# Delta rule: query and key norm moved into its projection, first tiles by quarters, third branch's head reordered

## Chip, cores and metric

One NeuronCore of one Trainium2 chip runs the whole program. The metric is device time in microseconds for one execution; lower is better. TensorE is PE, its weight load PEld, VectorE DVE, ScalarE ACT, GpSimd POOL, SyncE SP.

## What is computed

One transformer layer for a prompt of 1024 tokens and 8 sample tokens (T = 1032): a matmul with `w_in`, three branches (sparse attention, a gated delta rule, a gated linear scan), a merge, a mixture of experts and norms. The change touches the start of the second and of the third branch. Cut from the reference:

```python
u, new_buf = _short_conv(qkv_raw, conv_buf, conv_w)      # 4 taps, then silu
q, k, v = _split(u, (DN_HEADS * DN_DK, DN_HEADS * DN_DK, DN_HEADS * DN_DV))
q = _l2norm(q.reshape(B, L, DN_HEADS, DN_DK)) * DN_DK ** -0.5
k = _l2norm(k.reshape(B, L, DN_HEADS, DN_DK))
...
o, s_new = _gated_delta(q, k, v, beta, g, s0)
return _gated_rmsnorm(o, gate_raw, norm_w), new_buf, s_new
```

## The kernel before

The features of a tile lie on the 128 partitions, the 1032 tokens in the free dimension. Weights and inputs of a projection are split into two fp32r parts, high and low, and each product is three matmuls (lines 173 to 175, `product`). A tile of 128 output features is 3 thirds of 344 tokens x 8 blocks of the inner dimension x 3 = 72 matmuls.

`Tokens` (lines 135 to 168) brings the layer's input in four quarters: `load` issues four DMAs (line 152), `take_high` rounds on ACT (157), `take_low` subtracts on DVE (165).

`project` (178) runs a projection. POOL splits the weights of a tile (217, 219) into one of two buffers, which it may do once the tile before the previous one is done on PE. PE runs the tile into three of six PSUM banks, for which the copy of the tile before the previous one must be through (`z_copied`). ACT copies (255). It is called for the attention's 10 tiles, with `opening` (no staging of its own), and for the delta rule's 16 tiles, name `dnp`: 4 queries, 4 keys, 4 values, 4 gates. There PE first waits for all four quarters (`x.wait`, 167). For the first 12 tiles DVE then runs the convolution (1163 to 1171), after which ACT takes the silu (1177). ACT's order is fixed: copy of a tile, silu of that tile, copy of the next. The gate tiles go through one silu (261). Ahead of its first copy ACT also runs `decays.scalar` (1203 to 1215), which goes back and forth with `decays.vector` on DVE (1217 to 1233), queued there behind `take_low`.

`deltanet` (1846) then calls `inverse_norm` (1075): for each of the 8 query and key tiles POOL squares (1093), PE sums over the partitions with a matrix of ones in fp32 (1108), ACT takes the logarithm (1119) and the exponential with -0.5 (1125), DVE multiplies (1859). `decays.turn`, `exponential` and `take` (1235 to 1259) run in that block too. Then `deltanet_prompt` (1262) begins, whose first DMAs (1317, 1318) its PE waits for at 1331.

`hgrn2` (1864) is the third branch. Its block begins with the norm of the delta rule's output, four heads `d`: ACT squares (2104), PE sums (2047), ACT logarithm (2108), ACT exponential (2111), DVE multiplies (2242), POOL multiplies with the gate (1954). On PE all four sums stand ahead of the first two tiles of the new projection (`whole`, 2004); all use banks 2 and 3, so each waits for the logarithm before. On ACT the logarithms stand behind the four roundings. Then comes `forget(0)` (2128 to 2134) behind the fourth normed head, the copies of the second tile (2120), and the levels, which POOL begins at 1967 after it has split tile 3.

Of the kernel before, what the change touches and what calls it, by code (L numbers as in the profile page):

```python
# [22 lines left out]
P = 128  # L23
# [154 lines left out]
def project(c, name, wt, ntiles, dst, x, stage=None, gates=0, conv=None, opening=None, decays=None, gate=None):  # L178
# [10 lines left out]
    assert ntiles % 2 == 0  # L189
    with nc.sbuf_tensor(f"{name}_w", [P, 2, KT, P], F32) as wb, nc.sbuf_tensor(f"{name}_w2", [P, 2, 2, KT, P], FR) as w2, \  # L190
            nc.Block() as block:
        @block.sync
        def _(sp):
            if opening:
                opening.sync(sp)
            if decays:
                decays.sync(sp)
            with sp.Fori(0, ntiles // 2) as i:
                for j in range(2):
                    sp.wait_ge(w_split, 2 * i + j + 1)  # L200
                    sp.dma_start(wb[:, j], wt[2 * i + j]).then_inc(w_here[j], 16)
            if opening:
                opening.written(sp)

        @block.gpsimd
        def _(pool):
# [5 lines left out]
            with pool.Fori(0, ntiles // 2) as i:  # L212
                for j in range(2):
                    pool.wait_ge(w_here[j], 16 * i + 16)
                    pool.wait_ge(z_ready, 2 * i + j + 1)
                    pool.sem_inc(w_going, 1)
                    pool.tensor_copy(w2[:, j, 0], wb[:, j]).then_inc(w_high, 1)
                    pool.wait_ge(w_high, 2 * i + j + 1)
                    pool.tensor_tensor(w2[:, j, 1], wb[:, j], w2[:, j, 0], ALU.subtract).then_inc(w_split, 1)
# [3 lines left out]
        @block.tensor  # L223
        def _(pe):
            pe.sem_inc(z_ready, 2)
            if stage is not None:
                x.wait(pe)
            if opening:
                opening.tensor(pe)
            with pe.Fori(0, ntiles // 2) as i:  # L230
                for j in range(2):
                    pe.wait_ge(w_split, 2 * i + j + 3)
                    pe.wait_ge(z_copied, 2 * i + j + 1)
                    for n in range(NW):
                        out, tk = ps[:, 3 * j + n, 0:W], slice(n * W, (n + 1) * W)
                        for k in range(KT):
                            mm = product(pe, out, w2[:, j], x, k, tk, k == 0, k == KT - 1)
                    mm.then_inc(z_ready, 1)

        @block.scalar  # L240
        def _(act):
# [4 lines left out]
            if stage is not None:  # L246
                x.load(act, stage)
# [4 lines left out]
            with act.Fori(0, (ntiles - gates) // 2) as i:  # L252
                for j in range(2):
                    act.wait_ge(z_ready, 2 * i + j + 3)
                    act.activation(dst[:, 2 * i + j, :].rearrange("p (n w) -> p n w", n=NW),
                                   ps[:, 3 * j:3 * j + NW, 0:W], ACT.Copy).then_inc(z_copied, 1)
                    if conv:
                        conv.silu(act, i, j)
            for m in range(ntiles - gates, ntiles):
                act.wait_ge(z_ready, m + 3)  # L260
                act.activation(gate[:, m - ntiles + gates, :].rearrange("p (n w) -> p n w", n=NW),
                               ps[:, 3 * (m % 2):3 * (m % 2) + NW, 0:W], ACT.Silu).then_inc(z_copied, 1)

        @block.vector
        def _(dve):
# [6 lines left out]
            if conv:  # L272
                conv.vector(dve, z_copied)
# [801 lines left out]
def inverse_norm(c, name, x, ntiles, mean, post, load=None, after=None, decays=None, sync=None):  # L1075


    nc, ps = c.nc, c.ps
    s = Semaphores(c, name)
    with nc.sbuf_tensor(f"{name}_sq", [P, 2, T], F32) as sq, nc.sbuf_tensor(f"{name}_r", [P, H4, T], F32) as rr, nc.Block() as block:  # L1080
        @block.sync
        def _(sp):
            if load:
                load(sp).then_inc(s["in"], 16)
            if sync:
                sync(sp)

        @block.gpsimd
        def _(pool):
            for m in range(ntiles):  # L1090
                if m >= 2:
                    pool.wait_ge(s["ss"], m - 1)
                pool.tensor_tensor(sq[:, m % 2], x[:, m], x[:, m], ALU.mult).then_inc(s["sq"], 1)
            if after:
                for m in range(ntiles):
                    pool.wait_ge(s["done"], m + 1)
                    after(pool, m)

        @block.tensor
        def _(pe):  # L1100
            if decays:
                decays.turn(pe)
            for m in range(ntiles):
                pe.wait_ge(s["sq"], m + 1)
                if m >= 2:
                    pe.wait_ge(s["ln"], m - 1)
                for n in range(NW):
                    mm = pe.matmul(ps[:, 3 * (m % 2) + n, 0:W], c.ones[:], sq[:, m % 2, n * W:(n + 1) * W], start=True, stop=True)
                mm.then_inc(s["ss"], 1)

        @block.scalar
        def _(act):

            for m0 in range(0, ntiles, H4):
                for m in range(m0, m0 + H4):
                    act.wait_ge(s["ss"], m + 1)
                    if m >= H4:
                        act.wait_ge(s["done"], m - H4 + 1)
# [2433 lines left out]
```

## Time and profile before

| what | us |
|---|---|
| median of 3 runs (lowest, highest) | 2734.68 (2732.07, 2740.47) |
| the profiled execution, its own time | 2732.5 |
| its span | 2730.8 |
| busy PE, DVE, ACT, POOL | 2399.2, 1264.2, 1037.9, 699.9 |
| delta rule: first DMA to first matmul | 612.5 to 634.0 |
| delta rule: projection on PE | 634.0 to 816.9 |
| between projection and first chunk on PE | 816.9 to 857.2 |
| third branch: first DMA to first level's difference on POOL | 1052.5 to 1112.6 |

The profiled execution is 1.7 us longer than its span and 2.2 us shorter than the median. The stages follow each other with barriers, so a stage that ends earlier moves all that is behind it. A stage's own time is set by the engine that the others wait for in it; the busy shares of the whole span don't tell which that is.

### The profile page before, as it was taken

To read this page: it belongs to the slowest core of one execution; us is meant where nothing else is said; L and a number is where in the kernel's file an instruction comes from. 1 tells how busy PE (TensorE), PEld (TensorE's weight loads), DVE (VectorE), ACT (ScalarE), POOL (GpSimd) and SP (SyncE) were. 2 spreads that over 40 slices of the span, in tenths; PEclk is the share of its full clock that TensorE was granted. 3 is DMA by queue.
4 is the path that set the end of the run, shared out by engine and by line. 5 is a ranking of instruction groups with operands and counts; after the bars stand their busy time and mean duration, and the time that the engine had idled before them with its cause. 6 is when DMAs were issued, how large, how long until landed. Compare 5 with 4: busy or idle time off the path is not lost. (4 is left out here: it accounts for less than half of the span.)

```text
span 2730.8 us, 44109 instructions
## 1 busy us (share of the span) xinstructions
PE 2399.2 (88%) x17523; PEld 1991.4 (73%) x17523; DVE 1264.2 (46%) x2229; ACT 1037.9 (38%) x1472; POOL 699.9 (26%) x529
## 2 busy tenths in 40 slices
PE   8989799987996995888869999998989969999980
PEld 7967456667994884877758999997557747777770
DVE  1033356645524753643333221211455148888866
ACT  1000167664214333455441221210112247777754
POOL 2231045533323221643411122220004401011003
PEclk9989779998997997999979899999998989999995
DMA  4353710003100003100021131112121069999976
GB/s 136 92 159 118 159 68 2 1 4 116 46 25 6 2 2 130 63 25 32 9 97 62 43 128 46 46 46 86 47 93 72 1 253 370 392 394 394 402 292 256
DMA packets 86059, 321.80 MB, mean 118 GB/s; under 512 B 14638, under 2 KB 35774, under 8 KB 65974
## 3 DMA queue, kind: packets, MB, share of 16 engines
q1 hardware_dynamic: 64550, 265.94, 27.0%
q10 hardware_dynamic: 12752, 28.14, 3.1%
q0 software_dynamic: 8608, 25.65, 2.6%
q8 instruction: 104, 1.70, 0.3%
q14 instruction: 45, 0.36, 0.0%
HBM read 281.14 MB, written 42.74 MB: 119 GB/s over the span
## 5 line engine op out<-in xcount | busy, mean ns | idle before, releaser
L2990 DVE TENSOR_TENSOR ex_low<-ex_raw,ex_high 128x2048 fp32r<-128x2048 f32 x138 | 308.7, 2285 | 23.7 <-ACT ex_high L2986 23.1
L2986 ACT ACTIVATE ex_high<-ex_raw 128x2048 fp32r<-128x2048 f32 x138 | 256.3, 1910 | 23.3 <-ACT o L3180 15.4
L173 PE MATMUL ps<-hx_high,hx_w 128*128 128x344 f32 x576 | 190.1, 330 | 3.2 <-PEq L1757 3.2
L174 PE MATMUL ps<-hx_high,hx_w 128*128 128x344 f32 x576 | 187.7, 326 | 0.0
L175 PE MATMUL ps<-hx_low,hx_w 128*128 128x344 f32 x576 | 187.3, 325 | 0.0
L1036 POOL TENSOR_SCALAR np_z<-np_z,np_sm 128x640 f32<-128x640 f32 (+12 forms) x128 | 125.5, 1005 | 231.5 <-DVE np_sm L1002 231.5
L3001 PE MATMUL ps<-ex_high,ex_xh 128*128 128x512 f32 x368 | 150.4, 409 | 8.3 <-DVE ex_xl L3224 8.3
L3002 PE MATMUL ps<-ex_high,ex_xl 128*128 128x512 f32 x368 | 147.1, 400 | 0.0
L3003 PE MATMUL ps<-ex_low,ex_xh 128*128 128x512 f32 x368 | 147.0, 399 | 0.0
L173 PE MATMUL ps<-cv_high,dnp_w 128*128 128x344 f32 x384 | 123.6, 322 | 23.6 <-DVE cv_low L165 23.6
L3082 POOL DMA_INDIRECT o<-scratch_s_x,ex_row x23 | 41.0, 1782 | 387.5 <-DMA ex_row<-scratch_s_row 376.8
L173 PE MATMUL ps<-hx_high,hg_w 128*128 128x344 f32 x384 | 133.4, 347 | 1.7 <-ACT hg_z L2120 1.7
L983 DVE CUSTOM_DVE_ANT_0 np_z<-ps,np_near 128x512 f32<-128x512 f32 (+7 forms) x224 | 96.9, 465 | 79.6 <-PE ps L910 79.5
L174 PE MATMUL ps<-hx_high,hg_w 128*128 128x344 f32 x384 | 126.4, 329 | 0.0
L175 PE MATMUL ps<-hx_low,hg_w 128*128 128x344 f32 x384 | 126.1, 329 | 0.0
L1046 ACT ACTIVATE np_z<-np_z,np_sm 128x640 f32<-128x640 f32 (+15 forms) x192 | 112.2, 587 | 31.6 <-DVE np_sm L992 31.6
L174 PE MATMUL ps<-cv_high,dnp_w 128*128 128x344 f32 x384 | 123.2, 321 | 0.0
L175 PE MATMUL ps<-cv_low,dnp_w 128*128 128x344 f32 x384 | 123.1, 321 | 0.0
L2617 PE MATMUL ps<-mo_w,mT 128*128 128x512 f32 x256 | 113.7, 601 | 9.2 <-DMA mo_w<-in_w_out 9.0
L2507 DVE TENSOR_TENSOR mg_tmp<-mg_sg,ps 128x1032 f32<-128x1032 f32 x16 | 19.7, 1229 | 218.8 <-PE ps L2414 218.8
L173 PEld LDWEIGHTS ps<-hx_high,hx_w 128*128 128x128 f32 x576 | 111.6, 194 | 10.4 <-issue 10.1
L2398 POOL TENSOR_TENSOR hx_w<-hx_raw,hx_w 128x1536 fp32r<-128x1536 f32 x16 | 70.1, 4380 | 183.2 <-ACT hx_w L2456 177.9
(593 smaller groups left out, 6068.9 us busy)
## 6 DMA issues: line engine op xcount, KB each, us to landing
ex_raw<-in_w_eg SPq DMA_DIRECT2D x46, 1024.0 KB, 7.1
ex_raw<-in_w_eu SPq DMA_DIRECT2D x46, 1024.0 KB, 9.3
ex_raw<-in_w_ed SPq DMA_DIRECT2D x46, 1024.0 KB, 9.7
hx_raw<-in_w_mb SPq DMA_DIRECT2D x16, 768.0 KB, 4.4
scratch_s_rows<-o ACTq DMA_DIRECT2D x23, 512.0 KB, 8.6
dnp_w<-in_w_dn SPq DMA_DIRECT2D x16, 512.0 KB, 3.4
hg_raw<-in_w_hg SPq DMA_DIRECT2D x16, 512.0 KB, 3.4
ns_pg<-in_cache ACTq DMA_DIRECT2D x32, 192.0 KB, 2.6
```

The costliest lines, as they stand in the source:

```text
L173: pe.matmul(out, w[:, 0, k, :], x.high[:, k, tokens], start=first, stop=False)
L174: pe.matmul(out, w[:, 1, k, :], x.high[:, k, tokens], start=False, stop=False)
L175: return pe.matmul(out, w[:, 0, k, :], x.low[:, k, tokens], start=False, stop=final)
L983: o = dve.tensor_tensor_reduce(z[:, n % SLOTS, g, to:to + w], ps[:, (2 * k + g) % RING, col:col + w], t, 1.0, NEG, ALU.add, ALU.max, mx[:, ...
L1036: o = pool.tensor_scalar(zz, zz, sm[:, n % SLOTS, x:x + 1], None, ALU.mult)
L1046: o = act.activation(zz, zz, ACT.Exp, bias=sm[:, n % SLOTS, 12 + x:13 + x], accum_out=sm[:, n % SLOTS, 18 + x:19 + x])
L2617: mm = pe.matmul(ps[0:r, 2 * (t % 2) + n, :], mT[:, k, t * BLK:t * BLK + r], w[:, k, n * 512:(n + 1) * 512], start=(k == 0), stop=(k == KT ...
L2986: act.activation(self.high[:, q], self.raw[:, q], ACT.Copy).then_inc(self.high_done[q], 1)
L2990: eng.tensor_tensor(self.low[:, q], self.raw[:, q], self.high[:, q], ALU.subtract).then_inc(self.low_done[q], 1)
L3001: pe.matmul(out, xh, wh, start=first, stop=False)
L3002: pe.matmul(out, xl, wh, start=False, stop=False)
L3003: return pe.matmul(out, xh, wl, start=False, stop=final)
```

## The change

In `project` SP now issues, without a wait, the weights of tile 0, then (delta rule alone) the four quarters of the input, which ACT issued before, then the weights of tile 1, then the DMA of the decays. PE runs tile 0 quarter by quarter where the input is staged here, tile 1 as written out code, and the rest in loops.

`inverse_norm` is gone. `KeyNorm` takes its place: with projection tile m + 8, query or key tile m is squared on POOL ahead of the weight split, summed on PE behind the tile, and goes through logarithm and exponential on ACT between copy and silu; DVE multiplies behind the convolution of tile m + 8. It covers 1024 tokens; the 8 sample tokens of all tiles are done together in `finish`, a short block that also holds the decays' last part. The scratch tiles lie in `c.o01`, the sums in banks 6 and 7. Squares wait for the silu of tile m and for the sums of tile m - 2, and for the first two tiles for `begin_sums`, an increment that PE makes behind its loop over tiles 2 to 7.

In `hgrn2` SP issues the input's quarters behind the first weight tile; the squares move from ACT to DVE, ahead of `take_low`; the four sums use banks 0, 2, 4 and 0; and PE runs two sums, two thirds of tile 0 by quarters, two sums, and the rest. ACT runs two logarithms, two copies, two logarithms, four exponentials.

```diff
 # project: sync
+            sp.dma_start(wb[:, 0], wt[0]).then_inc(w_here[0], 16)
+            if stage is not None:
+                x.load(sp, stage)
+            sp.dma_start(wb[:, 1], wt[1]).then_inc(w_here[1], 16)
             if decays:
                 decays.sync(sp)
-            with sp.Fori(0, ntiles // 2) as i:
+            with sp.Fori(1, ntiles // 2) as i:
 # project: gpsimd
+            with pool.Fori(0, plain // 2) as i:
                 for j in range(2):
+                    split(i, j)
+            if norm:
+                with pool.Fori(plain // 2, ntiles // 2) as i:
+                    for j in range(2):
+                        norm.squares(pool, conv, 2 * i + j - plain, j)
+                        split(i, j)
 # project: tensor
             pe.sem_inc(z_ready, 2)
-            if stage is not None:
-                x.wait(pe)
...
+            pe.wait_ge(w_split, 3)
+            pe.wait_ge(z_copied, 1)
+            if stage is None:
+                whole(0)
+            else:
+                for q, ks in x.pieces():
+                    pe.wait_ge(x.s["low"], q + 1)
+                    for n in range(NW):
+                        for k in range(ks.start, ks.stop):
+                            mm = product(pe, ps[:, n, 0:W], w2[:, 0], x, k, third(n), k == 0, k == KT - 1)
+                mm.then_inc(z_ready, 1)
+            pe.wait_ge(w_split, 4)
+            pe.wait_ge(z_copied, 2)
+            whole(1)
...
+            with pe.Fori(1, plain // 2) as i:
                 for j in range(2):
+                    tile(i, j)
+            if norm:
+                norm.begin_sums(pe)
+                with pe.Fori(plain // 2, ntiles // 2) as i:
+                    for j in range(2):
+                        tile(i, j)
+                        norm.sums(pe, 2 * i + j - plain, j)
 # project: scalar
-                x.load(act, stage)
                 x.take_high(act, stage)
...
+            if norm:
+                norm.begin_roots(act)
+                with act.Fori(plain // 2, (ntiles - gates) // 2) as i:
+                    for j in range(2):
+                        copy(i, j)
+                        norm.root(act, 2 * i + j - plain, j)
                         conv.silu(act, i, j)
             for m in range(ntiles - gates, ntiles):
...
+                if norm:
+                    norm.root(act, m - plain, m % 2)
+class KeyNorm:
+    def squares(self, pool, conv, m, j):
+        zm = self.z[:, m, :]
+        pool.wait_ge(conv.s["silu"], m + 3)
+        pool.wait_ge(self.s["ss"], m + 1)
+        pool.tensor_tensor(self.few[:, m, :], zm[:, TP:T], zm[:, TP:T], ALU.mult)
+        pool.tensor_tensor(self.sq[:, j], zm[:, 0:TP], zm[:, 0:TP], ALU.mult).then_inc(self.s["sq"], 1)
+    def begin_sums(self, pe):
+        pe.sem_inc(self.s["ss"], 2)
+    def sums(self, pe, m, j):
+        pe.wait_ge(self.s["sq"], m + 1)
+        pe.wait_ge(self.s["ln"], m + 1)
+        for n in range(2):
+            mm = pe.matmul(self.c.ps[:, self.SUMS + n, :], self.c.ones[:], self.sq[:, j, n * 512:(n + 1) * 512], start=True, stop=True)
+        mm.then_inc(self.s["ss"], 1)
+    def root(self, act, m, j):
+        s, r = self.s, self.r[:, j]
+        act.wait_ge(s["ss"], m + 3)
+        act.wait_ge(s["scaled"], m + 1)
+        act.activation(r.rearrange("p (n w) -> p n w", n=2), self.c.ps[:, self.SUMS:self.SUMS + 2, :], ACT.Ln, bias=self.c.eps[:]).then_inc(s["ln"], 1)
+        act.wait_ge(s["ln"], m + 2)
+        act.activation(r, r, ACT.Exp, scale=-0.5).then_inc(s["r"], 1)
+    def scale(self, dve, m, j, by):
+        zm = self.z[:, m, :]
+        dve.wait_ge(self.s["r"], m + 1)
+        dve.scalar_tensor_tensor(zm[:, 0:TP], zm[:, 0:TP], by, self.r[:, j], ALU.mult, ALU.mult).then_inc(self.s["scaled"], 1)
+    def finish(self, decays):
...
 # hgrn2: tensor
-                for t in range(2):
-                    for n in range(NW):
-                        whole(t, n)
+                sums(0)
+                sums(1)
+                as_it_comes()
+                sums(2)
+                sums(3)
+                whole(0, 2)
+                for n in range(NW):
+                    whole(1, n)
+                pe.wait_ge(s["dln"], H4)
 # hgrn2: scalar
+                x.take_high(act, stage)
+                logarithm(0)
+                logarithm(1)
+                copy(0, 0)
+                copy(0, 1)
+                logarithm(2)
+                logarithm(3)
+                for d in range(H4):
+                    act.wait_ge(s["dln"], d + 1)
+                    act.activation(rd[d], rd[d], ACT.Exp, scale=-0.5).then_inc(s["dr"], 1)
+                copy(0, 2)
+                act.wait_ge(s["dnormed"], H4)
+                forget(0)
 # hgrn2: vector
+                for d in range(H4):
+                    dve.tensor_tensor(rd[d], od[:, d, 0:TP], od[:, d, 0:TP], ALU.mult).then_inc(s["dsq"], 1)
                 x.take_low(dve, stage)
```

## Rows read from the trace of the kernel before

**Rows 1.** Windows: stretch, its length, busy us of the engines, granted clock, DMA.
```profile
core 0: us, PE busy (x) PEld busy (x) DVE busy (x) ACT busy (x) POOL busy (x), PEclk, DMA share, GB/s
615.00:625.00 10.00, 0.00 (x0) 0.00 (x0) 3.75 (x2) 3.85 (x2) 1.83 (x2) 0.50 1.01 420
634.00:637.00 3.00, 2.96 (x10) 2.97 (x11) 2.74 (x3) 0.00 (x0) 1.93 (x1) 0.51 0.00 0
637.00:817.00 180.00, 179.95 (x1143) 179.66 (x1142) 85.16 (x117) 51.46 (x48) 48.96 (x29) 1.00 0.12 39
839.00:845.00 6.00, 5.84 (x10) 3.54 (x11) 1.23 (x2) 2.15 (x3) 0.00 (x0) 0.50 0.00 0
1052.00:1083.00 31.00, 11.57 (x14) 3.89 (x15) 13.20 (x6) 16.21 (x12) 10.14 (x4) 0.61 0.72 275
```

**Rows 2.** Waits of PE: who for whom, us in total, times, longest.
```profile
PE ps L173 <- DVE cv_low L165: 23.6, 1, 23.6
PE ps L2047 <- ACT hg_Gs L2108: 14.4, 2, 13.1
PE ps L1331 <- DMA dp_lo<-in_lo: 11.4, 1, 11.4
PE ps L1108 <- ACT l_r L1119: 5.0, 1, 5.0
```

**Rows 3.** Timeline of ACT, start of the delta rule: start, us, line, op, [idle before].
```profile
627.87 1.92 ACT L157 ACTIVATE cv_high<-dn_z 128x2064 fp32r<-128x2064 f32 x1 [0.58 <-DMA dn_z<-in_xT]
...
649.34 1.03 ACT L255 ACTIVATE dn_z<-ps 128x1032 f32 x1
656.84 1.28 ACT L1177 ACT_TABLE_LOAD   x1 [6.47 <-DVE cv_y L1171]
658.13 1.07 ACT L1177 ACTIVATE dn_z<-cv_y 128x1032 f32 x1
```

**Rows 4.** Timeline of DVE, same stretch.
```profile
627.32 6.39 DVE L165 TENSOR_TENSOR cv_low<-dn_z,cv_high 128x2064 fp32r<-128x2064 f32 x2 [1.04 <-ACT cv_high L157]
```

**Rows 5.** Groups of ACT, 648 to 817: form and count, busy, mean ns, idle before.
```profile
L1177 ACT ACTIVATE dn_z<-cv_y 128x1032 f32 x12 | 12.8, 1068 | 48.0 <-DVE cv_y L1171 47.9
L255 ACT ACTIVATE dn_z<-ps 128x1032 f32 x12 | 12.3, 1024 | 0.1
L255 ACT ACT_TABLE_LOAD x6 | 7.7, 1283 | 4.9 <-PE ps L175 4.8
L1177 ACT ACT_TABLE_LOAD x6 | 7.7, 1283 | 41.3 <-DVE cv_y L1171 41.3
```

**Rows 6.** Timeline of POOL: one weight split (16 alike), and the first two squares.
```profile
703.79 1.04 POOL L217 CAST dnp_w<-dnp_w 128x1024 fp32r<-128x1024 f32 x1 [7.81 <-PE ps L175]
704.91 2.38 POOL L219 TENSOR_TENSOR dnp_w<-dnp_w 128x1024 fp32r<-128x1024 f32 x1
...
818.63 3.77 POOL L1093 TENSOR_TENSOR l_sq<-dn_z 128x1032 f32<-128x1032 f32 x2 [20.16 <-SPq L1080]
```

**Rows 7.** Timeline of PE: a sum over partitions between two thirds, third branch.
```profile
1195.13 1.98 PE L2012 MATMUL ps<-o,ones 128*128 128x512 f32 x4
1196.55 0.72 PE L173 MATMUL ps<-hx_high,hg_w 128*128 128x344 f32 x1
1197.11 0.31 PE L174 MATMUL ps<-hx_high,hg_w 128*128 128x344 f32 x1
```

**Rows 8.** Groups of ACT, 817 to 857.
```profile
L1119 ACT ACTIVATE l_r<-ps,eps 128x1032 f32<-128x1032 f32 x8 | 8.9, 1120 | 11.9 <-PE ps L1108 11.9
L1125 ACT ACTIVATE l_r<-l_r 128x1032 f32<-128x1032 f32 x8 | 7.8, 1048 | 0.0
L1125 ACT ACT_TABLE_LOAD x1 | 1.3, 1283 | 0.0
```

**Rows 9.** Timeline of DVE and PE, end of the norm's block and first chunk.
```profile
849.41 4.66 DVE L1859 SCALAR_TENSOR_TENSOR dn_z<-dn_z,l_r 128x1032 f32<-128x1032 f32 x4 [9.18 <-ACT l_r L1125]
...
857.21 2.07 PE L1331 MATMUL ps<-small,dn_sel 4*128 4x128 f32 x8 [11.36 <-DMA dp_lo<-in_lo]
```

**Rows 10.** Timeline of the third branch's head, ACT, PE and POOL.
```profile
1068.13 1.92 ACT L157 ACTIVATE hx_high<-hg_z 128x2064 fp32r<-128x2064 f32 x1 [0.65 <-DMA hg_z<-in_xT]
...
1086.84 2.01 ACT L2111 ACTIVATE hg_Gs<-hg_Gs 128x1024 f32<-128x1024 f32 x2
...
1104.95 0.40 PE L173 MATMUL ps<-hx_high,hg_w 128*128 128x344 f32 x1 [1.70 <-ACT hg_z L2120]
...
1109.12 1.04 POOL L1941 CAST hg_w<-hg_raw 128x1024 fp32r<-128x1024 f32 x1 [3.54 <-PE ps L175]
```

More of the change, by code:

```diff
@@ L175, in product, with project @@
     return pe.matmul(out, w[:, 0, k, :], x.low[:, k, tokens], start=False, stop=final)
-def project(c, name, wt, ntiles, dst, x, stage=None, gates=0, conv=None, opening=None, decays=None, gate=None):
+def project(c, name, wt, ntiles, dst, x, stage=None, gates=0, conv=None, opening=None, decays=None, gate=None, norm=None):
     nc, ps = c.nc, c.ps
@@ L1072, in _ @@
                         exp(e, br, g)
[L1075 to L1101, printed above, removed]
-                decays.turn(pe)
[L1103 to L1118, printed above, removed]
-                    act.activation(rr[:, m % H4].rearrange("p (n w) -> p n w", n=NW), ps[:, 3 * (m % 2):3 * (m % 2) + NW, 0:W],
-                                   ACT.Ln, bias=c.eps[:], scale=mean).then_inc(s["ln"], 1)
-                if decays and m0 == 0:
-                    decays.exponential(act)
-                for m in range(m0, m0 + H4):
-                    act.wait_ge(s["ln"], m + 1)
-                    act.activation(rr[:, m % H4], rr[:, m % H4], ACT.Exp, scale=-0.5).then_inc(s["r"], 1)
-        @block.vector
-        def _(dve):
-            if load:
-                dve.wait_ge(s["in"], 16)
-            if decays:
@@ L2002, in piece, with as_it_comes, sums @@
                         mm.then_inc(s["projected"], 1)
+                def as_it_comes():
+                    pe.wait_ge(s["split"], 1)
+                    for q, ks in x.pieces():
+                        pe.wait_ge(x.s["low"], q + 1)
+                        for n in range(2):
+                            for k in range(ks.start, ks.stop):
+                                mm = product(pe, ps[:, PROJ + n, 0:W], w2[:, 0], x, k, third(n), k == 0, k == KT - 1)
+                            if ks.stop == KT:
+                                mm.then_inc(s["projected"], 1)
+                def sums(d):
+                    pe.wait_ge(s["dsq"], d + 1)
+                    if d == 3:
+                        pe.wait_ge(s["dln"], 1)
+                    for n in range(2):
+                        mm = pe.matmul(ps[:, DN[d] + n, :], c.ones[:], rd[d][:, n * 512:(n + 1) * 512], start=True, stop=True)
+                    mm.then_inc(s["dss"], 1)
                 def whole(t, n):
@@ L2143, in inverse_root, with logarithm @@
                     act.activation(norm, norm, ACT.Exp, scale=-0.5).then_inc(s["r"], 1)
-                for t in range(2):
-                    for n in range(NW):
-                        copy(t, n)
-                    if t == 0:
-                        act.wait_ge(s["dnormed"], H4)
-                        forget(0)
+                def logarithm(d):
+                    act.wait_ge(s["dss"], d + 1)
+                    act.activation(bank2(rd[d]), ps[:, DN[d]:DN[d] + 2, :], ACT.Ln, bias=c.eps[:], scale=1.0 / P).then_inc(s["dln"], 1)
+                x.take_high(act, stage)
[11 more added lines that the diff above has]
+                forget(0)
+                for n in range(NW):
+                    copy(1, n)
                 act.wait_ge(s["spilled"], 16)
```

148 lines of the change are left out of this document (84 added, 64 removed).

## The prediction

> **What bounds the kernel now.** I read the windows first, then PE's waits, then the timelines of the two heads. In the delta rule's projection PE is busy 179.95 of 180 us at full clock [rows 1]: there PE is the bound, and what is added to PE there is paid in full. Ahead of it PE stands still for 23.6 us, until the last low quarter of the input; ahead of the first chunk the wait for a DMA of 11.4 us hides a whole stage, the norm, in which PE has little to do [rows 2]. In the third branch's head PE is busy 11.57 of 31 us, at a clock of 0.61, and waits 14.4 us for logarithms that stand behind ACT's roundings [rows 1, 2]. So there are three holes; the change fills each, and pays on PE inside the projection.
>
> PE's tile time: 1152 matmuls of 16 tiles in 182.9 us, of which the first 10 take 2.96 us at half clock [rows 1]. At full clock a tile takes (182.9 - 3.0) / (1142 / 72) = 11.34 us. So the second tile ends at 634.0 + 2.96 + (144 - 10) x 0.1575 = 658.1.
>
> **1. Head of the projection: -10.4 us.** The input's four quarters, 4.2 MB, come at 420 GB/s [rows 1], 2.5 us each; today two weight tiles of 0.5 MB share the link. In the new order one weight tile comes first, the other last, so the last quarter lands some 1.3 to 1.7 us earlier and its rounding begins at 626.3, not 627.87 [rows 3]. Today the two last low quarters take 6.39 us for two [rows 4], until 633.7, with POOL's split of tile 1 beside them; in the new kernel I put the end at 631.3, the first low quarter at 622.8. PE then begins at 622.8 and has 72 matmuls, the first 10 at half clock as today: 2.96 + 62 x 0.1575 = 12.7 us, so tile 0 ends at 635.5 (the last quarter alone asks for 631.3 + 18 x 0.1575 = 634.1). Tile 1 ends at 646.8. Then something else is late: tile 2 needs the copy of tile 0, which ACT makes behind the decays; today it ends at 650.37 [rows 3]. The decays follow DVE's last low quarter, so they come 2.4 to 3 us earlier: copy done 647.7. Tile 2 starts there and not at 658.1: 10.4 us. If the decays don't move at all it is 658.1 - 650.4 = 7.7; if they were no obstacle, 11.3. Later copies keep pace: copy, convolution and silu take, from rows, 1.03 us (start 649.34), then until 656.84, a table load and 1.07, to 659.2, in all 9.9, under 11.34 [rows 3, 5]. The attention's projection has the same code with nothing to hide, PE there never waited at its tile borders; I cost its edits at nothing.
>
> **2. PE pays for the sums: +12.7 us inside the projection.** A sum of 1024 columns with the ones matrix between two thirds: from 1195.13 to the second matmul behind it at 1197.11, less the 0.16 that one matmul takes, is 1.82 us [rows 7]. Seven of the eight stand ahead of the last tile's end: 12.7. The eighth is in step 4. If they came at the price of the four records alone (1.42) it would be 9.9; with another 0.2 each for waits, 14.1.
>
> **3. A new wait at the ninth tile: +7.2 us.** POOL's first square waits for `begin_sums`, which PE reaches only behind tile 7, and the split of tile 8 is queued behind that square. Today this split runs during tile 7. So PE waits for a small square (0.25 estimated from the sizes), a square (3.77 / 2 = 1.9), the cast and the subtraction (704.91 + 2.38 - 703.79 = 3.5) [rows 6]: 5.7 us. After a wait of 5.0 us PE ran at half clock for the 6 us that followed [rows 1, 2]; so here the clock is lost too. At the head the half clock lasted 2.96 us and cost half of that, 1.5 us; I take that, with bounds of 0 and 3.0 (half of those 6 us). From tile 10 on the squares wait for the sums two back, and POOL has 11.3 us for 5.7 us of work: no wait. Range of the step: 4.5 (the increment runs ahead of PE's queue by a microsecond) to 8.9.
>
> The rest is meant to hide. ACT, tile with an even number, from its end on PE: table load 1.28, copy 1.02, load, logarithm 1.12, load, exponential 1.05, together 7.0 us [rows 5, 8]; DVE's convolution runs beside it until 8.8 (2.3, and 6.5 from the copy's end 650.37 to 656.84 [rows 3]), then load and silu to 11.2. The period of PE is now 11.34 + 1.82 = 13.2. DVE's multiply, 4.66 / 4 = 1.17 us [rows 9], falls behind the convolution, 10.0. So ACT and DVE have some 2 us to spare per tile, and two PSUM buffers to carry a late one. ACT's table loads grow by 20 (ten in tiles 8 to 11, twelve with the gates, two in the last block, less the four of the old stage), 25.7 us of ACT time, all beside PE's 13.2.
>
> Here the Trainium skill speaks against the change (ScalarE: Activation LUTs, Table sets: the hidden batching unit): batch calls by set, not by function. The old stage did that, the new does not. By that page's What ACT_TABLE_LOAD costs a switch is about 2.66 us with its drain; the trace has 1283 ns and the activation right behind it (656.84 to 658.13) [rows 3], so I keep to the trace.
>
> **4. Between projection and first chunk: -25 us.** Today the last matmul ends at 816.9, the last multiply at 854.07, and PE's first matmul of the chunks is at 857.21 [rows 9]: 40.3. New, from the end of tile 15: copy 1.03 (the sums of 1.4 beside it), load 1.28, logarithm 1.12, load 1.28, exponential 1.05, multiply 1.2, gives 7.0; a barrier 0.4; in the last block load 1.28, a small logarithm 0.25, load 1.28, two small exponentials 0.5, small multiplies 0.8, gives 4.1 (the small ones estimated at a few tenths); barrier and the DMA of the masks as today, 857.21 - 854.07 = 3.1, and 0.4. Sum 15.0 to 15.5. 40.3 - 15.3 = 25.0; bounds 23.5 and 26. What is late next is still that DMA of the masks.
>
> **5. Third branch's head: -7 us.** Input on one queue behind one weight tile: last rounding done at 1068.4, against 1070.05 [rows 10]; last low quarter at about 1071.5. Sums 0 and 1 are long done by then. The fourth quarter of two thirds ends at 1073.3, sums 2 and 3 at 1076.3, logarithm 3 at 1077.4, load, first exponential done at 1079.6. Today it is 1086.84 + 1.0 = 1087.85 [rows 10]: 8.2 earlier. Behind that the same chain runs as today, through DVE's four multiplies, `forget(0)` and the copy of the second tile's first third; PE's last third starts at 1096.7, not 1104.95. But PE has then been idle for 9 us instead of 1.70 [rows 10], so this third will run at half clock at first: +1.2 to +3.9. POOL's split of tile 3, today at 1109.12 [rows 10], and all the levels behind it come 7 us earlier. Bounds 4 (clock gone for the whole third, last quarter late) and 9.
>
> **Sum.** -10.4 + 12.7 + 7.2 - 25.0 - 7.0 = -22.5. From the profiled execution's own 2732.5: 2710.0. The three runs' median is 2.2 us above that execution; I forecast 2710. All bounds on the good side: -11.3 + 9.9 + 4.5 - 26 - 9 = -31.9 (2701); all on the bad side: -7.7 + 14.1 + 8.9 - 23.5 - 4 = -12.2 (2720).
>
> **Rivals.**
> A. *The third head's gain is lost* (chance 0.11). POOL multiplies with the gate, four times, behind the normed heads, and SP's write of two megabytes must land before POOL's second level. For it: both are on the chain. Against: both start from the same exponentials, 8 us earlier too. Price 7: 2717.
> B. *The clock is lost in the projection* (0.05): slower. Each tile now ends in a change of matmul kind and waits on two semaphores. If the granted clock, 1.00 over 180 us today and 0.50 behind a wait of 5.0 us [rows 1, 2], stayed at half (1.2 instead of 2.4 GHz) in four of the last eight tiles, that is 4 x 11.34 = 45 us: 2755. It decides from two tiles on (22.7 us, the whole gain). Against: sums at full rate are work for PE, and the third branch keeps full clock across the same pattern [rows 7].
> C. *The norm does not hide* (0.04): ACT's and DVE's chain becomes the period. It needs more than 13.2 us; for each of the four tiles with a convolution, a root that delayed the silu by its whole 4.7 us would give 16.2, 3 us a tile, 12 in all: 2722.
> D. *The drain of each table load is real* (0.02): loads would cost a visible extra at the four that stand on the path of step 4, 5.5 us, and some 3 us in tiles 8 to 11: 2718. Rows 3 speak against it. The Trainium skill's figure for the drain (ScalarE: Activation LUTs, What ACT_TABLE_LOAD costs) is 1.38 us.
> E. *Something unnamed eats most of it* (0.04): within 0.3%, 2727 to 2743.
>
> **How the numbers follow.** The forecast has 0.74. It, A and D lie between 2700 and 2722, and I take C's edge in; the range is 2700 to 2722. Within 0.3% of 2734.7, about what a measurement of this kernel can tell from no change, is 2726.5 to 2742.9: 0.05 (E, and a mild C or B). Slower: 0.05 (B). Faster 0.90.
>
> **What would show it.** PE's first `dnp` matmul near 623 and its third tile near 648 (step 1); matmuls of the sums about 1.8 us between tiles (2); one idle of 5.7 us on PE at the ninth tile released by POOL's subtraction, followed by half clock (3); 15 us between the last projection matmul and the first chunk (4); first exponential of the third head 27 us behind its first DMA instead of 35 (5). I am wrong if PE waits at every tile from the ninth on, if the copy of tile 0 stays where it is, or if the first level of the third branch starts no earlier against the start of its block.

## The result, and the profile after

The changed kernel takes 2724.8 us (median of 20 runs, 2718.6 to 2730.9), the kernel before 2732.7 us (20 runs, 2727.6 to 2740.5): ratio 0.997, 95% interval 0.9962 to 0.9978. It is faster, by some 8 us. 2710 was forecast, with a range of 2700 to 2722; the time lies above it. The profiled execution took 2728.1 us, its span is 2726.4.

Each landmark is given against the first DMA of its own block (612.5 and 1052.5 before; 612.4 and 1046.7 after), so that nothing earlier counts:

| landmark, us | before | after | gain | forecast |
|---|---|---|---|---|
| PE's first matmul of the delta rule | 21.5 | 11.0 | 10.6 | 11.2 |
| its third tile | 45.6 | 35.7 | 10.0 | 10.4 |
| end of the last projection matmul | 204.4 | 223.3 | -18.9 | -9.5 |
| first DMA of the chunks (the masks) | 241.9 | 236.3 | 5.6 | 15.5 |
| third branch: first difference on POOL | 60.1 | 54.3 | 5.8 | 7.0 |
| sum of the last two | | | 11.4 | 22.5 |

So both places gain, half of the forecast in all, and nearly all that is missing is missing in the projection. Of the 11.4 us the medians show 8, and the two profiled spans 4.4. The rest lies in stretches whose code the change leaves alone: from that difference to the merge 458.6 us before and 461.1 after, from there to the end 1159.6 and 1164.3. In the profiles of the experiments that leave the first of them alone it took 457.7 to 461.3 us. Why it varies stays open.

The waits of PE after, over the whole span; they answer to [rows 2]. Columns: who waits for whom, us in total, times, longest.

```profile
PE ps L173 <- DVE cv_low L165: 13.0, 1, 13.0
...
PE ps L173 <- ACT hg_z L2199: 9.1, 1, 9.1
...
PE ps L1183 <- PEq L192: 5.7, 1, 5.7
PE ps L1154 <- ACTq L1158: 5.3, 1, 5.3
...
PE ps L1407 <- DMA dp_lo<-in_lo: 4.5, 1, 4.5
...
PE ps L173 <- POOL dnp_w L224: 3.8, 1, 3.8
...
PE ps L173 <- ACT dn_z L292: 1.5, 4, 0.6
```

The wait for the input fell from 23.6 to 13.0, that for the masks from 11.4 to 4.5, and the 14.4 for the third branch's logarithms are gone, with 9.1 ahead of its second tile's last third. The wait for POOL's subtraction was foreseen. That with the releaser "ACTq L1158" was not: line 1158 is `begin_roots`, an increment on ACT that PE's first sum needs, and nothing in the prediction prices it.

The windows of the projection after; columns as in [rows 1].

```profile
648.00:706.00 58.00, 56.74 (x356) 55.60 (x355) 38.02 (x45) 15.10 (x14) 19.79 (x10) 1.00 0.14 45
718.00:723.00 5.00, 1.17 (x9) 0.89 (x7) 4.75 (x5) 0.00 (x0) 4.92 (x5) 1.00 0.00 0
723.00:735.00 12.00, 12.00 (x67) 12.00 (x68) 8.02 (x6) 3.27 (x3) 7.04 (x3) 0.86 0.25 87
736.00:741.40 5.40, 0.09 (x1) 0.00 (x0) 4.41 (x7) 0.27 (x1) 0.00 (x0) 0.90 0.00 0
741.40:745.00 3.60, 3.57 (x5) 1.53 (x6) 1.10 (x3) 1.71 (x2) 0.00 (x0) 0.50 0.01 2
745.00:836.00 91.00, 91.00 (x531) 85.01 (x530) 45.87 (x40) 52.59 (x46) 36.85 (x25) 0.99 0.08 25
```

Before, PE was busy 179.95 of 180 us; now it runs 356 matmuls in the 58 us of tiles 2 to 6 where 368 of 0.1575 us would fit, and stands still twice, at 719 and 736. Behind each stop the clock is lower: 0.86 over 12 us (67 matmuls where 76 would fit), and 0.50 over the 3.6 us behind the second. From 745 on, with sums, roots and silus all beside it, PE is busy 91.00 of 91.

The timeline of PE around the two stops. Columns: start, us, line, operation, [idle before, releaser].

```profile
718.80 0.32 PE L175 MATMUL ps<-cv_low,dnp_w 128*128 128x344 f32 x1
722.95 0.45 PE L173 MATMUL ps<-cv_high,dnp_w 128*128 128x344 f32 x1 [3.83 <-POOL dnp_w L224]
...
741.43 3.75 PE L1154 MATMUL ps<-o,ones 128*128 128x512 f32 x4 [5.35 <-ACTq L1158]
```

From start to start of their first matmuls the tiles take, in the profile after: 13.36, 11.34 for tiles 0 and 1; 12.15, 11.62, 12.03, 11.78, 11.88 for 2 to 6; **15.44, 21.24, 14.39** for 7 to 9; and 13.04 to 13.05 for each from 10 on, against 12.75 for tile 0 and 11.33 for every later one before. All that is unforeseen in the projection sits in tiles 2 to 9.

The timeline of ACT after, the same stretch:

```profile
714.95 1.28 ACT L292 ACT_TABLE_LOAD   x1
716.25 1.03 ACT L292 ACTIVATE dn_z<-ps 128x1032 f32 x1
731.45 1.28 ACT L1253 ACT_TABLE_LOAD   x1 [14.16 <-DVE cv_y L1236]
732.74 1.07 ACT L1253 ACTIVATE dn_z<-cv_y 128x1032 f32 x1
733.71 1.02 ACT L292 ACTIVATE dn_z<-ps 128x1032 f32 x1
741.13 1.06 ACT L1253 ACTIVATE dn_z<-cv_y 128x1032 f32 x1 [6.40 <-DVE cv_y L1236]
```

Tile 7's silu starts at 741.13; the increment is queued behind it, and PE starts its first sum at 741.43. It comes so late because ACT waited 14.16 us for tile 6's convolution. The timeline of POOL says why:

```profile
660.86 2.96 POOL L224 TENSOR_TENSOR dnp_w<-dnp_w 128x1024 fp32r<-128x1024 f32 x1
...
717.02 0.20 POOL L1144 TENSOR_TENSOR dn_few<-dn_z  x1 [17.36 <-PEq L1148]
717.19 1.89 POOL L1145 TENSOR_TENSOR o<-dn_z 128x1024 f32 x1
719.03 1.05 POOL L222 CAST dnp_w<-dnp_w 128x1024 fp32r<-128x1024 f32 x1
720.15 2.67 POOL L224 TENSOR_TENSOR dnp_w<-dnp_w 128x1024 fp32r<-128x1024 f32 x1
722.78 0.20 POOL L1144 TENSOR_TENSOR dn_few<-dn_z  x1
722.94 2.87 POOL L1145 TENSOR_TENSOR o<-dn_z 128x1024 f32 x1
725.76 1.03 POOL L222 CAST dnp_w<-dnp_w 128x1024 fp32r<-128x1024 f32 x1
726.87 3.25 POOL L224 TENSOR_TENSOR dnp_w<-dnp_w 128x1024 fp32r<-128x1024 f32 x1
```

And DVE's timeline beside it, the convolution's small operation (8 columns) three times:

```profile
661.82 2.03 DVE L1235 SCALAR_TENSOR_TENSOR cv_y<-cv_hist,cv_cw,cv_y 128x8 f32<-128x8 f32 x1 [0.25 <-DVE cv_y L1231]
...
665.23 0.23 DVE L1235 SCALAR_TENSOR_TENSOR cv_y<-cv_hist,cv_cw,cv_y 128x8 f32<-128x8 f32 x1 [0.18 <-DVE cv_y L1236]
...
728.03 2.11 DVE L1235 SCALAR_TENSOR_TENSOR cv_y<-cv_hist,cv_cw,cv_y 128x8 f32<-128x8 f32 x1 [0.16 <-DVE cv_y L1236]
```

An operation of 0.23 us takes 2.03 when it begins during POOL's subtraction, and ends with it: 661.82 + 2.03 = 663.85, 660.86 + 2.96 = 663.82. Again at 728.03: 730.14 against 730.12. All 14 operations of this kind that take over 0.4 us in this trace end 0.02 us behind a subtraction or a square of POOL. POOL pays as well: its square is 1.89 us at 717.19 and 2.87 at 722.94, the subtraction 2.67 to 3.25 against 2.38 for the tiles from 2 on before [rows 6] (4.28 and 4.30 for tiles 0 and 1, beside DVE's low quarters). The Trainium skill has the rule (SBUF — State Buffer, Who interferes with whom): a DVE instruction with two SBUF inputs and a GpSimd instruction that reads SBUF shut each other out, and whoever issued first holds the way to the end. The trace agrees: 2.03 and 2.11 us instead of 0.23, each to the end of POOL's subtraction.

The two engines met in the kernel before too, but at another operation. DVE's first, a copy of three columns, which takes 0.17 us alone (734.98 after), and POOL's subtraction, both from the trace before:

```profile
682.54 2.10 DVE L1163 COPY cv_st<-dn_z  x1 [3.63 <-ACT dn_z L255]
682.24 2.38 POOL L219 TENSOR_TENSOR dnp_w<-dnp_w 128x1024 fp32r<-128x1024 f32 x1
```

ACT's two waits for the convolution were 6.96 and 8.06 us there (tiles 2 and 3, to 679.02 and 690.36), and are 8.75 and 8.37 after (to 680.52 and 692.17): 2.1 us more for two tiles. Before, ACT's copy starts 0.5 or 1.6 us behind the end of its tile, and the copy of three columns falls into the subtraction that POOL makes there; after, it starts 10.5 to 11.1 us behind (tiles 1 to 5), and the small operation falls into the subtraction behind the end of the next tile.

So the theory after this reading is: PE is 10 us earlier, and the chain ACT copy, DVE convolution, ACT silu is not (its first copy, behind the decays, starts at 646.90 against 649.34, 2.4 us earlier). That chain has become the bound in tiles 2 to 7; its lag then turns into a stop, since an increment PE needs is queued behind it.

### The profile page after: what moved, and what is told of

Its sections match the earlier page's. It is cut to its first block and busy times, and to the rows that moved or that the text cites. A ratio compares the mean times of both kernels' runs of the same rounds, so it can differ in the third digit from the quotient of the medians.

```text
span 2726.4 us, 44158 instructions
## 1 busy us (share of the span) xinstructions
PE 2401.3 (88%) x17509; PEld 1994.8 (73%) x17509; DVE 1284.8 (47%) x2235; ACT 1056.9 (39%) x1487; POOL 705.0 (26%) x537
## 5 line engine op out<-in xcount | busy, mean ns | idle before, releaser
L3084 DVE TENSOR_TENSOR ex_low<-ex_raw,ex_high 128x2048 fp32r<-128x2048 f32 x138 | 308.5, 2284 | 24.2 <-ACT ex_high L3080 23.6
L3080 ACT ACTIVATE ex_high<-ex_raw 128x2048 fp32r<-128x2048 f32 x138 | 256.3, 1911 | 23.0 <-ACT o L3274 15.3
L173 PE MATMUL ps<-cv_high,dnp_w 128*128 128x344 f32 x384 | 128.7, 335 | 18.4 <-DVE cv_low L165 13.0
L174 PE MATMUL ps<-cv_high,dnp_w 128*128 128x344 f32 x384 | 124.6, 324 | 0.0
L173 PEld LDWEIGHTS ps<-hx_high,hx_w 128*128 128x128 f32 x576 | 111.5, 194 | 10.8 <-issue 10.5
```

What stands on the lines that cost most here:

```text
L173: pe.matmul(out, w[:, 0, k, :], x.high[:, k, tokens], start=first, stop=False)
L174: pe.matmul(out, w[:, 1, k, :], x.high[:, k, tokens], start=False, stop=False)
L3080: act.activation(self.high[:, q], self.raw[:, q], ACT.Copy).then_inc(self.high_done[q], 1)
L3084: eng.tensor_tensor(self.low[:, q], self.raw[:, q], self.high[:, q], ALU.subtract).then_inc(self.low_done[q], 1)
```

## The experiments

Each is the changed kernel with one edit unless said otherwise; ratios are to the kernel before (the changed kernel: 0.997). The diffs are cut. "Length" is from PE's first projection matmul to the first of tile 15 (after: 200.4 us; before: 171.4), "masks" the chunks' first DMA against the first DMA of the projection's block (after 236.3, before 241.9).

**Where the second stop comes from.** Both increments moved to the start of their engines:

```diff
             pe.sem_inc(z_ready, 2)
+            if norm:
+                norm.begin_sums(pe)
...
                 act.sem_inc(z_copied, 2)
+            if norm:
+                norm.begin_roots(act)
```

> Edit to the changed kernel: the two opening increments (begin_sums on PE, begin_roots on ACT) are made at the start of the projection's block instead of behind the loops over the plain tiles. In the changed kernel's trace PE's matmuls stand still for 4.15 us ahead of tile 8 and for 5.67 us ahead of the first sum, each time followed by half clock. Theory 1 (the two handshakes hold PE, the second because ACT has fallen behind): both gaps go; tile 8 costs 5.6 us less, the first sum and tile 9 some 7.9 us less; the last projection matmul starts near 822 instead of 835.7, and the median falls by 10 to 14 us against the changed kernel (near 2712). Rival (ACT's and DVE's chain of copy, convolution and silu is the bound by then, the increments only show it): PE waits for the copies instead, tiles 8 to 11 come 14 us or more apart, the last projection matmul stays past 829, and the gain is under 6 us.

The same with `begin_roots` alone:

> Edit to the changed kernel: only begin_roots on ACT is made at the start of the block; begin_sums stays. It tells the two handshakes apart. Theory 1: the gap of 4.15 us ahead of tile 8 stays, the gap of 5.67 us ahead of the first sum goes with its half clock, some 7.9 us in all; median near 2717, last projection matmul near 828. Rival (the first sum then waits for something else, the copy of tile 7 that tile 9 needs, made at 734.7 today): under 3 us of gain.

Measured: 2716.45 us (ratio to before 0.9946, 0.9925 to 0.9967) and 2719.4 us (0.9952, 0.9935 to 0.997); lengths 192.9 and 192.2, masks 228.8 and 228.1. The second stop was the increment's place: with it moved alone, length falls by 8.2 us, where 7.9 were expected. The first stop is another thing. With both moved it goes too, and yet nothing is won over one moved (0.9946 and 0.9952 lie within each other's intervals), so the 10 to 14 us under the changed kernel that were expected of both did not come (6.6 by the ratios): the waits of PE with both (620 to 840) show what takes its place.

```profile
PE ps L173 <- ACT dn_z L295: 4.1, 6, 1.3
PE ps L1156 <- ACT o L1166: 1.9, 1, 1.9
```

Six waits for copies and one for the logarithm: ACT is behind, and PE waits in small pieces for what it waited for in one. The increments are not the bound, the chain is.

**Is it POOL beside DVE?** POOL's subtraction is left out for tiles 2 to 7, so their low weights are not made; the cast stays:

```diff
-            with pool.Fori(0, plain // 2) as i:
+            with pool.Fori(0, 1 if norm else plain // 2) as i:
...
+                        pool.tensor_copy(w2[:, j, 0], wb[:, j]).then_inc(w_high, 1)
+                        pool.wait_ge(w_high, 2 * i + j + 1)
+                        pool.sem_inc(w_split, 1)
```

> Edit to the changed kernel: POOL leaves out the subtraction (the low part of the weights) of tiles 2 to 7 of the delta rule's projection; those tiles use a stale low part, so the output differs. In the changed kernel tiles 2 to 7 come 11.85 us apart on average (648.05 to 718.96) though 72 matmuls take 11.34, and in each tile one small operation of the convolution on DVE takes 2.0 us instead of 0.23, ending together with POOL's subtraction. Theory 2 (DVE's two-input operations and POOL's exclude each other, which stretches DVE's chain beyond PE's tile): the small operation is back at 0.23 us, tiles are 11.34 us apart, tile 7 ends some 2.5 to 3 us earlier against the start of the block. Rival (ACT's chain with its table loads is too long by itself): tiles stay 11.8 us apart.

Measured: 2714.98 us (0.9933, 0.9916 to 0.9949); length 190.3, masks 226.2; tiles 3 to 6 at 11.33, the second stop gone. The small operation in DVE's groups (form and count, busy, mean ns, idle before), first the changed kernel, 660 to 706, then this one, 672 to 716:

```profile
L1235 DVE SCALAR_TENSOR_TENSOR cv_y<-cv_hist,cv_cw,cv_y 128x8 f32<-128x8 f32 x12 | 9.9, 825 | 2.4 <-DVE cv_y L1236 1.4 <-DVE cv_y L1231 1.0
```

```profile
L1243 DVE SCALAR_TENSOR_TENSOR cv_y<-cv_hist,cv_cw,cv_y 128x8 f32<-128x8 f32 x14 | 6.3, 452 | 2.7 <-DVE cv_y L1244 1.7 <-DVE cv_y L1239 1.0
```

The mean falls to 0.45 us and not to the 0.23 expected, since the cast is left and DVE still meets it (0.74 to 0.79 us then). From the copy of tile 2 to that of tile 4 the chain now takes 20.5 us. Two engines shutting each other out is a part of the chain, and without it the chain keeps pace.

**Is it ACT's table loads?** ACT's two loops with a convolution written out, so that the same operations stand in one straight run (the loop for the attention's projection is kept):

```diff
-            with act.Fori(0, min(plain, ntiles - gates) // 2) as i:
+                for i in range(plain // 2):
                     for j in range(2):
                         copy(i, j)
                         conv.silu(act, i, j)
...
-                with act.Fori(plain // 2, (ntiles - gates) // 2) as i:
+                for i in range(plain // 2, (ntiles - gates) // 2):
```

> Edit to the changed kernel: ACT's two loops of the delta rule's projection are written out, so that no iteration begins with a table load ahead of its first copy. In the changed kernel ACT's chain of copy, convolution and silu is 23.8 us for two tiles, PE's 22.7, one load in front of each even tile's copy is 1.28 of it. Theory 2 (the chain, longer than PE's tile, leaves ACT a tile behind, and begin_roots, behind tile 7's silu, then holds PE's first sum): with 22.5 us or less the lag shrinks, plain tiles come 11.34 to 11.5 us apart, the gap of 5.67 us ahead of the first sum goes; the last projection matmul starts 190 to 193 us behind the first (200.5 today), as with the subtraction left out (190.4); median near 2715. Rival (the loads are hidden by waits, the lag comes from POOL alone): tiles stay 11.8 apart and the gap stays; median near 2725.

Measured: 2717.88 us (0.9946, 0.9927 to 0.9965); length 191.0, masks 226.9; tiles 1 to 6 at 11.33 or 11.34, the second stop gone. ACT's groups from 648 to 706, the changed kernel:

```profile
L1253 ACT ACT_TABLE_LOAD x3 | 3.8, 1283 | 26.3 <-DVE cv_y L1236 26.3
L292 ACT ACT_TABLE_LOAD x2 | 2.6, 1283 | 0.0
```

and this one:

```profile
L1259 ACT ACT_TABLE_LOAD x1 | 1.3, 1283 | 9.1 <-DVE cv_y L1242 9.1
```

A loop's body (two tiles) begins with a load for the copy and has one more for the first silu, 1.28 us each and on the chain: the load ahead of a copy delays the convolution, the one ahead of the silu is in front of the next copy. Written out, one load serves all of tiles 0 to 7. So the chain is cured from either side, by 9.4 us here and by 10.1 there; neither cause is "the" cause, the chain has 23.8 us for two tiles against PE's 22.7, and either repair puts it below: 21.7 from the copy of tile 2 to that of tile 4 here, 20.5 there.

**What do the quarters bring?** PE waits for the whole input ahead of its first tile:

```diff
             else:
+                x.wait(pe)
                 for q, ks in x.pieces():
```

> Edit to the changed kernel: PE waits for all four low quarters before tile 0, all else as it is. Undoes the quarters alone. Theory 2: PE starts 8 us later, but then ACT is not behind, PE's tiles are 11.34 apart, and begin_roots comes in time; the stall at tile 8 stays. The last projection matmul starts about 196 us behind the time at which the quarters' PE would have started, that is 4 us earlier against the start of the block than in the changed kernel; median 2 to 5 us below it. Rival (the head's 8 us are a gain and stay one): the last projection matmul comes 8 us later, median near 2732.

Measured: 2723.25 us (0.9964, 0.9946 to 0.9981), not to be told from the changed kernel's own 0.997. PE starts 8.2 us later (+19.2) and is 2.8 us *earlier* at tile 15 (+208.6 against +211.4), masks at 233.4. With a PE that starts later the chain is not late, tiles 1 to 6 take 11.33 or 11.34 (a copy starts 0.5 or 1.6 us behind its tile again, and the small operation takes 0.23 us in all of them), and the second stop is gone. As the changed kernel stands, its earlier start buys nothing.

**What is the norm's move worth by itself?** The old block `inverse_norm` back, the new heads kept:

```diff
-        project(..., conv, decays=decays, gate=gate, norm=norm)
-        norm.finish(decays)
+        project(..., conv, decays=decays, gate=gate)
+        inverse_norm(c, "l2", z, 8, 1.0, ...)
```

> Edit to the changed kernel: the norm of queries and keys is taken back into its own block behind the projection, as before; the first tile by quarters and the third branch's head stay. Theory 2: PE starts at 623 instead of 634, but ACT's chain lets tiles come 11.8 us apart until the values are through (12 tiles, some 4 us lost); the projection ends some 5 us earlier than before, the old norm costs its 40 us, the third branch gives 5.8; in all 10 us less than before, near 2724, as much as the whole change. So the norm's move by itself is worth about nothing as it stands. Rival (the norm's move carries the change): near 2732 to 2735.

Measured: 2728.29 us (0.9981, 0.9969 to 0.9993), between what was expected (2724) and the rival (2732 or more). PE begins 10.3 us earlier than before (+11.2 against +21.5), but the last tile starts at +189.1 against +192.9: 3.8 are left, and 6.5 went, nearly all in tiles 2 to 12, at 11.5 to 12.2 each. There is no norm in that projection, so this loss is the new head's own. Masks at 239.5, so the norm's move adds 3.2 us to that (236.3): of the 5.6 us that the change gains there, more than half is the norm's.

**The third branch.** Two copies of the second tile ahead of the wait for the normed heads:

```diff
                 copy(0, 2)
+                copy(1, 0)
+                copy(1, 1)
                 act.wait_ge(s["dnormed"], H4)
                 forget(0)
-                for n in range(NW):
-                    copy(1, n)
+                copy(1, 2)
```

> Edit to the changed kernel, third branch: ACT makes the first two copies of the second projection tile ahead of forget(0) instead of behind it. Today PE's last third of that tile waits 9.1 us for such a copy, then runs at half clock at first, and POOL's split of tile 3 (1097.5) waits for it. Theory 3 (this wait holds the first level's difference on POOL, today 54.3 us behind the block's first DMA): PE's wait goes, POOL goes straight from the split of tile 2 to that of tile 3, the first difference comes at about 49.5 us, just behind DVE's scan, 4 to 5 us earlier; 3 to 5 us of that reach the end. Rival (SP's write of the delta rule's output, which POOL's second level waits for, is late next): the first difference is early but the second level is not; under 2 us.

Measured: 2721.52 us (0.9963, 0.9948 to 0.9978). PE's wait of 9.1 us is gone (of what it waits for next, L2123, 5.3 and 0.6 us become 7.9 and 5.4), but the first difference comes at 51.9 instead of 54.3, 2.4 us where 4 to 5 were expected. In the median that is too little to be told from the changed kernel. The timeline of POOL in this kernel:

```profile
1087.05 2.04 POOL L2017 CAST hg_w<-hg_raw 128x1024 fp32r<-128x1024 f32 x1
1089.17 4.30 POOL L2019 TENSOR_TENSOR hg_w<-hg_raw,hg_w 128x1024 fp32r<-128x1024 f32 x1
1093.43 1.04 POOL L2043 TENSOR_TENSOR o<-hg_Gs 128x512 f32<-128x512 f32 x1
```

and of DVE:

```profile
1089.03 2.28 DVE L2302 TENSOR_TENSOR_SCAN hg_Gs<-hg_one,hg_lf 128x1024 f32<-128x1024 f32 x1
```

The split, 3.5 us alone, now falls beside DVE's scan for `forget` and takes 6.4: 2.9 us of the gain go there. That it is the same quarrel of DVE and POOL is read from these rows; no run takes it away.

The new `hgrn2` alone in the kernel before:

> Edit to the kernel before: only the third branch's head is changed (input behind one weight tile on SP, squares on DVE, sums between the quarters, four logarithms in two pairs); projection and norm of the delta rule stay as before. Theory 3 (the head's gain is its own): the first difference on POOL comes 54.3 us behind the block's first DMA instead of 60.1, and 5 to 6 us of that are in the median: 5.5 us under the kernel before, ratio 0.998. With the 2.4 us of the old norm with new first tiles and the 3.2 us that the norm's move adds, the parts then add up to the whole change's 8 to 11 us. Rival (what the head gains is lost again in the levels, whose stretch to the merge was 461.1 us in the changed kernel and 458.6 before): median within 3 us of the kernel before.

Measured: 2727.33 us against 2731.9 (0.9987, 0.9977 to 0.9997), the difference at 53.7 from the block's start, 6.4 earlier than before. So the third head's gain does reach the end at least in part: 3.5 us by the ratio (interval 0.8 to 6.3), 4.6 by the medians.

**All the repairs together**: both increments early, ACT's loops written out, and the two copies ahead.

> Combination, meant to beat both kernels: ACT's loops written out, begin_sums and begin_roots at the block's start, first two copies of the third branch's second tile ahead of forget(0). Theory 2: with the chain short enough neither handshake nor copy holds PE; tiles 0 to 7 at 11.34 to 11.5, tiles 8 to 15 at 13.04; the last projection matmul starts 185 to 187 us behind the first (200.5 in the changed kernel); with 3.5 us from the third branch the median is 16 to 19 us under the changed kernel's 2725: 2706 to 2709. Rival (the chain stays the bound in tiles 8 to 11, where each has three table loads and POOL squares beside the convolution): 190 us, median 2712 or more.

Measured: 2705.42 us (0.9898, 0.988 to 0.9916), 27.5 us under the kernel before, and with its whole interval below the changed kernel's as well. Length 183.6, masks 219.4, difference 52.3. Its windows, columns as in [rows 1]:

```profile
623.00:634.00 11.00, 11.00 (x62) 11.00 (x61) 10.34 (x6) 3.77 (x3) 5.38 (x2) 0.84 0.43 156
634.00:708.00 74.00, 74.00 (x472) 74.00 (x471) 51.34 (x62) 20.67 (x20) 33.30 (x16) 1.00 0.15 50
708.00:812.00 104.00, 104.00 (x615) 97.30 (x614) 57.59 (x63) 58.17 (x51) 43.37 (x30) 1.00 0.11 32
```

PE is busy all 189 us. The second early increment, which won nothing over the first while the chain was late, now removes the stop at tile 8: 183.6 against 191.0 with the loops alone, where PE's only wait between the projection's start and end was 4.3 us for POOL's subtraction ahead of that tile.

## Why the prediction missed

Two steps failed. "Later copies keep pace" (step 1) put the chain of ACT and DVE at no cost, and it cost 2.8 us; and "The rest is meant to hide" (step 3) put `begin_roots` at none, and the stop that it made cost 8.2 us, by the run with it moved alone. The stop that was foreseen cost 1.8 less than its 7.2, so tiles 2 to 9 hold 9.3 of the 11.1 us that are missing.

**Step 1: the start was right, "Later copies keep pace" failed.** PE began at 623.35 (622.8 foreseen), tile 2 at 648.05 (647.7). But that sentence counted copy, convolution and silu once, as 9.9 us with the load ahead of the silu, and set it against 11.34. It left out the load ahead of every second copy, which stands in [rows 5] (six of them, on L255), and it took the convolution from tile 0, where DVE hardly met POOL (6.47 us, against 6.96 and 8.06 for tiles 2 and 3). In the trace before, ACT's idle time released by PE is 4.8 us ahead of six even copies [rows 5], 0.8 us in two tiles: with DVE and POOL as they met then, that was all the slack the chain had, and it was read past. After, copies come 23.8 us apart for two tiles, start to start:

```profile
646.90 1.03 ACT L292 ACTIVATE dn_z<-ps 128x1032 f32 x1
...
669.44 1.28 ACT L292 ACT_TABLE_LOAD   x1
670.73 1.03 ACT L292 ACTIVATE dn_z<-ps 128x1032 f32 x1
```

Those are tiles 0 and 2; tile 4 follows at 694.54, and tile 6, with POOL standing still from 699.67 on, at 716.25, 21.7 behind it. The loads, the quarrel and the early start are shown by three experiments, each of which ends the lag alone: it takes all three to make it. Cost in tiles 2 to 6: 2.8 us.

**Step 2: right.** Tiles with a sum take 13.04 to 13.05, 1.70 more than 11.34, where 1.82 was foreseen: 11.9 us for seven, not 12.7.

**Step 3: the first stop as named, a second one missed.** The stop ahead of tile 8 came where and through what was foreseen, 4.15 us from matmul to matmul and not 5.7: POOL saw the increment at 717.02, 1.8 us ahead of PE's last matmul of tile 7, beyond the "microsecond" of the lower bound. (With 5.7 for the wait and 0 to 3.0 for the clock the step's own terms give 4.7 to 8.7, not 4.5 to 8.9; nothing hangs on it.) "The rest is meant to hide" then priced roots, loads and multiplies, and never `begin_roots`, which is queued behind tile 7's silu exactly as `begin_sums` is behind tile 7. Once POOL was free it did two squares and two splits back to back (717.0 to 730.1), tile 6's convolution took 13.8 us beside them, so its silu, tile 7's copy, convolution and silu, and with them the increment, came late. Tiles 7 to 9 cost 51.07 us where a tile and two with sums are 11.34 + 2 x 13.04 = 37.42: 13.65 us instead of 7.2. With `begin_roots` moved alone 8.2 of these go, and 5.4 are left for the first stop. One half of the step is right for every later tile: from 745 on logarithm, exponential, their loads and the multiplies hide wholly.

The Trainium skill asks for calls batched by table set (ScalarE: Activation LUTs, Table sets: the hidden batching unit). The prediction turned that down because loads of 1.28 us fit beside 13.2. From tile 10 on they do; in the plain tiles, where nothing had been added, they were on the path, and loops written out, with one load for all copies and silus, are worth 9.4 us. That the activation follows a load at once holds in the trace after too (731.45 + 1.28 to 732.74).

**Step 4: right.** From the end of the last projection matmul to the first matmul of the chunks it is 851.87 - 835.69 = 16.2, with 15.3 foreseen; before, 40.3. The DMA of the masks is what is late, as named.

**Step 5: right in mechanism.** 5.8 us, not 7: the first exponential starts 27.1 us behind the block's first DMA and is done after 28.1, where 27.1 was foreseen for its end, and most of what is missing is this 1.0. The second tile's last third waits 9.12 us and starts at half clock (its second matmul takes 0.49 us instead of 0.31), as named. The rows, PE:

```profile
1091.78 0.63 PE L173 MATMUL ps<-hx_high,hg_w 128*128 128x344 f32 x1 [9.12 <-ACT hg_z L2199]
```

and POOL, whose first difference is the landmark:

```profile
1100.98 1.04 POOL L2043 TENSOR_TENSOR o<-hg_Gs 128x512 f32<-128x512 f32 x1
```

**Sum of the miss.** 22.5 foreseen less 11.4 measured is 11.1: start 0.4, tiles 2 to 6 2.8, tiles 7 to 9 6.5, sums -0.8, step 4 0.9, step 5 1.2, together 11.0. The other 3.5 us, from 11.4 to the medians' 7.9, stay open, in stretches whose code is the same.

**The rivals.** C is the one that came, in another place: the chain of ACT and DVE does become the bound, but in the plain tiles and through an increment: 2.8 + 6.5 = 9.3 us where C had 12. C looked only at tiles with a root, where from tile 10 on it does not hold. A fell: the third head's gain arrives, at least in part. B fell: a granted clock of 0.99 from 745 on. D fell too: behind each load shown the activation starts at once. What bounded the range badly is that every bound was on a step's size, and none on an engine that no step named.

## What to carry to other kernels

Before an earlier start is credited, work out what the engines behind it need per tile, from copy to copy, with every table load and at the speed they have beside their neighbour, and set that against the tile: idle time in front of PE may be what kept a slower chain hidden. An increment that opens a new phase belongs at the start of its engine's program, as far as what it guards allows; behind a loop, it turns that engine's lag into a stop of the other and a spell of half clock. Where several repairs each end one bound, try them together: one alone shows only the next bound.

## What the runs showed of the hardware

- A DVE operation of 8 columns takes 0.23 us alone and 2.03 or 2.11 where it began early in POOL's subtraction; a copy of three columns took 2.10 instead of 0.17 (before, 682.54). POOL's own operations stretch from 1.89 to 2.87 (square) and from 2.39 to 4.30 (subtraction beside a scan).
- The sum behind the second stop took 3.75 us (741.43) at a granted clock of 0.50; the last one of the projection, with no stop ahead of it, took 1.88 (835.53).
- In a loop of ACT whose round is two tiles of copy and silu, a table load of 1283 ns stands ahead of the round's first copy and of its first silu; written out, one stands in all of tiles 0 to 7. Here that was on the path.
- POOL saw PE's increment 1.8 us ahead of the matmul that stands in front of it in the program.
